# Root of the q/k head norm per projection tile, bias mask elsewhere, q and k transposes between early gate tiles

**Profile.** One profiled execution on the slowest core, in us unless ns is written; L12 is line 12 of the kernel. 1 busy time (PEld: TensorE's weight loads), 2 busy tenths in 40 slices (PEclk: granted clock), 3 DMA queues, 4 the chain that ended last, 5 costly groups with the idle time before them and its releaser, 6 DMA issues.

```text
span 1682.6 us, 22716 instructions
## 1 busy us (share of the span) xinstructions
PE 1631.4 (97%) x8581; PEld 1377.7 (82%) x8581; DVE 1297.7 (77%) x1130; ACT 1046.9 (62%) x923; POOL 80.4 (5%) x97
## 2 busy tenths in 40 slices
PE   6989999999998998999999999999999999999997
PEld 5878789999787877888888888888888888888886
DVE  4765685455676567888888888888888888888886
ACT  5445653333544565677777777777777777776774
POOL 4402000000140001000000000000000000000000
PEclk9999999999999999999999999999999999999999
DMA  9525355555452339799899899899899999999990
GB/s 300 191 91 110 119 173 191 184 182 194 153 197 86 103 104 371 266 368 371 324 370 369 324 366 371 321 373 368 320 374 352 335 372 340 349 374 326 364 335 27
DMA packets 222178, 454.66 MB, mean 270 GB/s; under 512 B 8576, under 2 KB 62368, under 8 KB 222112
## 3 DMA queue, kind: packets, MB, share of 16 engines
q1 hardware_dynamic: 220800, 450.95, 75.1%
q0 software_dynamic: 1024, 2.10, 1.0%
q10 hardware_dynamic: 288, 0.72, 0.1%
HBM read 452.69 MB, written 1.05 MB: 270 GB/s over the span
## 4 chain that ended last, share of the span: by engine, by line
PE 90%; DVE 5%; DMA 1%; POOL 1%; ACT 1%; issue 1%; SPq 0%; DVEq 0%; POOLq 0%
PE bank L1231 27%; PE bank L1232 27%; PE bank L1233 27%; PE bank L1267 2%; PE bank L1253 2%; PE bank L1463 2%; PE bank L1501 1%; DMA w_slot<-in_w_in 1%; DVE gate_area L917 1%; DVE w_slot_lo L383 1%; PE bank L1282 1%; PE bank L1544 1%; POOL head_rstd L582 1%; PE bank L1344 1%; DVE probT_area L894 1%
## 5 line engine op out<-in xcount | busy, mean ns | idle before, releaser
L383 DVE TENSOR_TENSOR w_slot_lo<-w_slot,w_hi 128x2048 fp32r<-128x2048 f32 (+1 forms) x429 | 966.6, 2262 | 214.2 <-ACT w_hi L376 213.2
L376 ACT CAST w_hi<-w_slot 128x2048 fp32r<-128x2048 f32 x429 | 816.3, 1905 | 318.7 <-PE bank L1233 306.2
L1231 PE MATMUL bank<-w_hi,a_hi 128*128 128x512 f32 x1208 | 478.6, 396 | 9.2 <-DVE a_lo L870 3.9
L1232 PE MATMUL bank<-w_slot_lo,a_hi 128*128 128x512 f32 x1208 | 475.9, 394 | 0.0
L1233 PE MATMUL bank<-w_hi,a_lo 128*128 128x512 f32 x1208 | 474.8, 393 | 0.0
L1231 PEld LDWEIGHTS bank<-w_hi,a_hi 128*128 128x128 f32 x1208 | 228.0, 189 | 59.8 <-DVE w_slot_lo L383 10.7
L1233 PEld LDWEIGHTS bank<-w_hi,a_lo 128*128 128x128 f32 x1208 | 227.5, 188 | 49.2
L1232 PEld LDWEIGHTS bank<-w_slot_lo,a_hi 128*128 128x128 f32 x1208 | 227.9, 189 | 47.0
L1232 PE MATMUL bank<-w_slot_lo,b_hi 128*128 128x512 f32 x448 | 175.8, 392 | 0.0
L1233 PE MATMUL bank<-w_hi,b_lo 128*128 128x512 f32 x448 | 175.4, 392 | 0.0
L1231 PE MATMUL bank<-w_hi,b_hi 128*128 128x512 f32 x448 | 175.3, 391 | 0.0
(11 more groups left out here) (158 smaller groups left out, 1380.8 us busy)
## 6 DMA issues: line engine op xcount, KB each, us to landing
w_slot<-in_moe_w_gu SPq DMA_DIRECT2D x224, 1024.0 KB, 5.3
w_slot<-in_moe_w_down SPq DMA_DIRECT2D x112, 1024.0 KB, 5.0
w_slot<-in_w_in SPq DMA_DIRECT2D x44, 1024.0 KB, 5.1
w_slot<-in_ffn_w_gu SPq DMA_DIRECT2D x22, 1024.0 KB, 5.0
w_slot<-in_ffn_w_down SPq DMA_DIRECT2D x11, 1024.0 KB, 5.0
w_slot<-in_w_out SPq DMA_DIRECT2D x8, 1024.0 KB, 5.1
w_slot<-in_w_branch SPq DMA_DIRECT2D x8, 768.0 KB, 4.5
bias_sb<-in_na_rpb POOLq DMA_DIRECT2D x32, 64.0 KB, 6.7
```

The costliest lines, as they stand in the source:

```text
L376: nc.scalar.copy(hi_slot[n % HI_RING][:, 0:WIDTH[n]], raw[:, 0:WIDTH[n]]).then_inc(hi_ready, 1)
L383: eng.tensor_tensor(lo, raw, hi, ALU.subtract).then_inc(lo_ready, 1)
L1231: nc.tensor.matmul(place, lhs[0], rhs[0], start=first, stop=False)
L1232: nc.tensor.matmul(place, lhs[0], rhs[1], start=False, stop=False)
```

**Old kernel.**

- time, median of 3 (lowest to highest): 1687.44 us (1686.67 to 1688.93)
- span of the profiled execution: 1682.6 us
- the profiled execution's own time: not recorded apart from its span
- busy: TensorE matmul, VectorE, ScalarE, GpSimd: 1631.4, 1297.7, 1046.9, 80.4 us
- chain that ended last, share of TensorE, VectorE, GpSimd: 90%, 5%, 1%
- mean granted TensorE clock: 0.993

**Computes.**

```python
for layer in range(DEPTH):                     # 2 layers; 16 q heads, 12 k heads, 64 wide
    h = rms_norm(x, norm_gains[layer, 0])
    proj = h @ w_in[layer]                     # q 1024 | k 768 | v 768 | gates 3072 columns
    ...
    qa = rms_norm(to_heads(q_all[..., :QA_W], NA_HEADS), qk[0, 0])
    ka = rms_norm(to_heads(k_all[..., :KA_W], NA_HEADS), qk[0, 1])
    oa = neighbourhood_attention(qa, ka, va, na_rpb[layer])    # learned bias + column mask
    qb = axial_rope(rms_norm(to_heads(...)), ang_row, ang_col)
    ob = gqa_attention(qb, kb, vb)
    qc = apply_rope(rms_norm(to_heads(...)), ang_1d)
    oc = dilated_attention(qc, kc, vc)
    ...
    merged = gt[:, :, 0] * ya + gt[:, :, 1] * yb + gt[:, :, 2] * yc     # gt = sigmoid(gate)
    x = x + merged @ w_out[layer]
    h2 = rms_norm(x, norm_gains[layer, 1])
    x = x + (swiglu(h2, ...) if layer % 2 == 0 else moe_swiglu(h2, ...))
```

**Patch.**

- GpSimd takes the root for each projection group of at most 8 heads (8, 8, 8, 4 heads; four steps in place of two) as soon as that group's two sums are there.
- The bias mask of layer 0 moves to behind the first of these steps; that of layer 1 moves into layer 0's feed-forward part.
- TensorE: two gate halves, the four transpose groups of q (waiting for q alone), a third gate half, the three groups that are left (waiting for k), and the fourth gate half, in place of four gate halves and then seven groups.
- Copies of the transposes: ScalarE takes groups 0 to 3 and 5, VectorE 4 and 6. ScalarE copies the second gate tile out after them.

```diff
@@ -108,6 +108,10 @@
 MASKED_TILES = [i for i, (u, g) in enumerate(SCORE_TILES) if UNITS[u][3] != "B"]
 QKT_PAIRS = QK_HEADS // 4
 QKT_BANKS = (6, 7, 2, 3)
+Q_PAIRS = Q_HEADS // 4
+QKT_DVE = [g for g in range(Q_PAIRS, QKT_PAIRS) if (g - Q_PAIRS) % 2 == 0]
+QKT_ACT = [g for g in range(QKT_PAIRS) if g not in QKT_DVE]
+HEAD_TILES = -(-QK_HEADS // 8)
 GATE_PAIRS = GATE_W // (2 * P)
 EARLY_PAIRS = 2
 
@@ -319,7 +323,7 @@
         tab_ready, bias_ready = sem("tab_ready"), sem("bias_ready")
         qk_ready = sem("qk_ready")
         qkT_done = sem("qkT_done")
-        qkT_ready = [sem("qkT_even_ready"), sem("qkT_odd_ready")]
+        qkT_ready = [sem("qkT_ready_dve"), sem("qkT_ready_act")]
         gate_copied = sem("gate_copied")
         score_done, score_masked = sem("score_done"), sem("score_masked")
         max_ready, exp_done = sem("max_ready"), sem("exp_done")
@@ -574,8 +578,9 @@
                     own(nc.gpsimd.tensor_scalar(first, first, second, EPS, ALU.add, ALU.add))
                     nc.gpsimd.tensor_tensor(rstd[:, b:b + 1], first, neg_half[:, 0:1], ALU.pow).then_inc(rstd_ready, 1)
 
-            def head_power(layer, lo, hi, pieces):
-                pool.wait_ge(ss_done, 8 * layer + pieces)
+            def head_power(layer, n):
+                lo, hi = 8 * n, min(8 * n + 8, QK_HEADS)
+                pool.wait_ge(ss_done, 8 * layer + 2 * n + 2)
                 v = ss[:, :, lo:hi]
                 own(nc.gpsimd.tensor_scalar(v, v, 1.0 / HEAD, EPS, ALU.mult, ALU.add))
                 half = neg_half[:, 0:BLOCKS * (hi - lo)].rearrange("p (b h) -> p b h", b=BLOCKS)
@@ -618,13 +623,17 @@
                 if layer == 0:
                     load_bias(0)
                 rope_tables(layer)
-                head_power(layer, 0, Q_HEADS, 4)
-                head_power(layer, Q_HEADS, QK_HEADS, 8)
-                bias_mask(layer)
+                for n in range(HEAD_TILES):
+                    head_power(layer, n)
+                    if layer == 0 and n == 0:
+                        bias_mask(0)
                 if layer + 1 < DEPTH:
                     pool.wait_ge(score_masked, len(MASKED_TILES) * (layer + 1))
                     load_bias(layer + 1)
                 norm_power(2 * layer + 1)
+                if layer + 1 < DEPTH:
+                    pool.wait_ge(ffn_act_ready, FFN_STEPS // 2)
+                    bias_mask(layer + 1)
 
 
             pool.wait_ge(gain_row_loaded, 16)
@@ -745,12 +754,14 @@
                     act.wait_ge(qk_ready, 4 * (layer + 1))
                     act.dma_start(qk_gain[:, :], gains_by_layer[layer + 1].partition_broadcast(P))\
                         .then_inc(qk_gain_loaded, 16)
-                for p in range(EARLY_PAIRS):
-                    gate_out(layer, p)
-                for g in range(1, QKT_PAIRS, 2):
+                gate_out(layer, 0)
+                for g in QKT_ACT:
+                    if g == Q_PAIRS + 1:
+                        split.dense(used(layer, "gate", EARLY_PAIRS - 1) + 1)
                     act.wait_ge(qkT_done, QKT_PAIRS * layer + g + 1)
                     nc.scalar.copy(qkT[:, 2 * g:2 * g + 2, :].rearrange("p c t -> p (c t)"),
                                    bank[QKT_BANKS[g % 4]][:, :]).then_inc(qkT_ready[1], 1)
+                gate_out(layer, 1)
                 for u in range(NU + 1):
                     if u:
                         probT_out(layer, u - 1)
@@ -904,7 +915,7 @@
                 return nc.vector.tensor_tensor(dst, ra, rb, ALU.add)
 
             def qk_norm_rope(layer, qk, splits_to):
-                dve.wait_ge(head_rstd_ready, 2 * layer + qk + 1)
+                dve.wait_ge(head_rstd_ready, HEAD_TILES * layer + (Q_HEADS // 8 if qk == 0 else HEAD_TILES))
                 dve.wait_ge(qkv_copied, QKV_TILES * layer + 4 * (qk + 1))
                 if qk == 0:
                     dve.wait_ge(tab_ready, layer + 1)
@@ -1026,7 +1037,7 @@
                 split.dense(used(layer, "qkv", QKV_TILES - 1) + 2)
                 qk_norm_rope(layer, 1, used(layer, "gate", 0) + 1)
                 split.dense(used(layer, "gate", EARLY_PAIRS - 1))
-                for g in range(0, QKT_PAIRS, 2):
+                for g in QKT_DVE:
                     dve.wait_ge(qkT_done, QKT_PAIRS * layer + g + 1)
                     nc.vector.tensor_copy(qkT[:, 2 * g:2 * g + 2, :].rearrange("p c t -> p (c t)"),
                                           bank[QKT_BANKS[g % 4]][:, :]).then_inc(qkT_ready[0], 1)
@@ -1330,22 +1341,26 @@
                     if j:
                         last.then_inc(w_used, 1)
 
-                for i in range(2 * EARLY_PAIRS):
-                    gates(i)
-                copied = [(QKT_PAIRS + 1) // 2 * layer, QKT_PAIRS // 2 * layer]
+                gates(0)
+                gates(1)
                 for g in range(QKT_PAIRS):
                     if g == 0:
+                        pe.wait_ge(qk_ready, 4 * layer + 2)
+                        pe.wait_ge(qkv_copied, QKV_TILES * layer + 8)
+                    if g == Q_PAIRS:
+                        gates(2)
                         pe.wait_ge(qk_ready, 4 * layer + 4)
-                        pe.wait_ge(qkv_copied, QKV_TILES * (layer + 1))
                     if g >= 4:
-                        pe.wait_ge(qkT_ready[g % 2], copied[g % 2] + g // 2 - 1)
+                        pe.wait_ge(qkT_ready[1], len(QKT_ACT) * layer + QKT_ACT.index(g - 4) + 1)
                     for c in range(2):
                         for b in range(BLOCKS):
                             last = nc.tensor.transpose(bank[QKT_BANKS[g % 4]][:, c * SEQ + b * P:c * SEQ + (b + 1) * P],
                                                        qk_sb[:, b, (2 * g + c) * P:(2 * g + c + 1) * P], ident)
                     last.then_inc(qkT_done, 1)
-                pe.wait_ge(qkT_ready[0], (QKT_PAIRS + 1) // 2 * (layer + 1))
-                pe.wait_ge(qkT_ready[1], QKT_PAIRS // 2 * (layer + 1))
+                gates(3)
+                pe.wait_ge(qkv_copied, QKV_TILES * (layer + 1))
+                pe.wait_ge(qkT_ready[0], len(QKT_DVE) * (layer + 1))
+                pe.wait_ge(qkT_ready[1], len(QKT_ACT) * (layer + 1))
                 for u in range(NU + 1):
                     if u:
                         prob_transposes(layer, u - 1)
```

**Predicted.** The prediction took TensorE to bound the kernel nearly throughout, except one hole per layer. Gains of about 6.2 us in layer 0 and 6.5 us in layer 1, given as 12.5 us, led to 1675 us, range 1671 to 1681.

**Effect.** New time over old: 0.9922, so faster.

The change made the kernel faster: 1675.49 us (median of 4 runs, 1670.84 to 1677.78) against 1688.18 us (4 runs, 1686.67 to 1689.44). The ratio is 0.9922, 95% interval 0.9907 to 0.9937.

A forecast was written before the change was run, and what follows sets the result against it.

The forecast's parts named there:

- That TensorE waits for k and the mask makes k late: Before the scores, each layer: TensorE idles 4.48 us in layer 0; GpSimd's 4.61 us mask shuts VectorE out of k's scaling.
- k 6 to 8 us earlier: Before layer 0's transposes: without the mask and with a smaller root, k is rotated 6 to 8 us earlier, at 83 to 85 us.
- That the new order closes the hole: Before the scores: TensorE needs k only after three gate halves and q's transposes, about 86 us, so its wait vanishes.
- 4 us for the transposes, held up by their copies until now: Before layer 0's scores: transposes alone need some 4 us of 10.4 us; the earlier 4.97 us included waits for copies.
- The prediction's sum: Both stretches before the scores: about 6.2 us gained in layer 0 and 6.5 us in layer 1, given as 12.5 us.
- That both gains reach the end: After the scores begin: TensorE's chain bounds the kernel again, so both layers' gains, 12.5 us, should reach the end.
- That the moved masks cost nothing: Projection and feed-forward part: masks may hold VectorE up to 4.6 us each, but weight tiles run ahead, so nothing charged.
- The way to the other side, that ScalarE's five copies come late: Late ScalarE copies, and masks blocking VectorE, stall about 9 us per layer, ending at 1693 us; chance of slower 0.03.

**Why the prediction was right, and where it was not.**

The forecast was 1675 us, within 1671 to 1681; measured were 1675.49. The main cause of the gain is that the bias mask left its place behind k's root. There it held VectorE off k's first scaling (5.38 us where the other block's took 0.97), k was rotated 4.4 us too late, and TensorE stood still for 4.5 us in each layer. With the rest of the change kept and only the mask put back behind k's root, the two stretches from the first early gate matmul to the scores grew by 10.1 of the 14.6 us that the change had won, and the kernel took 1685.54 us; with the mask moved alone, they shrank by 11.1 us, and the kernel took 1681.57 us against 1689.65 us before in the same series.

- **That TensorE waits for k and the mask makes k late:** right, shown by both of these runs. The trace agrees with a rule of the Trainium skill (SBUF — State Buffer, section "SBUF: two separate sides"): VectorE and GpSimd share a pair of ports as an exclusive lock, the first to start keeps it for its whole instruction, and an operation of VectorE with two SBUF inputs needs it against a GpSimd operation that reads SBUF. The mask started at 78.43 us and ran for 4.61 us, the scaling started at 78.49 us and took 4.4 us more than its own time. The other way round, in the feed-forward part, a subtraction that started at 317.50 us made the mask, recorded from 317.52 us, take 6.74 us.
- **k 6 to 8 us earlier:** right. k was rotated 16.1 us after the first gate matmul before (91.1 less 75.0 us) and 9.1 us after it now (86.7 less 77.6), 7.0 us earlier. With the mask moved alone it was 11.7 us, so the mask gave 4.4 us of this and the root by tile 2.5 us. On the clock of the trace k came at 86.7 us and not at 83 to 85, since the first gate matmul itself came 2.6 us later in the profiled run.
- **That the new order closes the hole:** this step failed. The prediction put k's arrival against the new order, "after three gate halves and q's transposes". But what closed the hole is k's earlier arrival: k arrives 9.1 us after the first gate matmul and four gate halves take 11.5 us, so the old order has no wait for k either. With the old order put back and the rest of the change kept, the stretches were only 1.2 us longer and the kernel took 1673.06 us, no more than with the new order. With the new order alone the kernel was slower than before, 1692.03 against 1689.65 us: the same wait came behind the third gate half, and the stretches were 1.0 us longer.
- **4 us for the transposes, held up by their copies until now:** mis-sized, and for a wrong reason. Done for q and for k apart they take 1.91 and 1.5 us, in one row with the old copies 3.22 us at a granted clock of 1.00. Before, they took 4.97 and 5.60 us at means of 0.66 and 0.58 (1.2 GHz at first, then 2.4 GHz) because TensorE had just stood still for 4.5 us. That is the rule of the Trainium skill (TensorE: Matmul & The Clock Gate, section "What's actually happening") that an idle TensorE falls to 1.2 GHz and sustained work brings 2.4 GHz back; the traces agree: with the new order alone, the transposes behind a wait of 7.27 us ran at 0.50 and the gate half after them at 0.94. Each layer's stretch therefore gained more than was forecast: 6.7 and 7.9 us against about 6.2 and 6.5. The prediction's sum has two small slips besides: 10.4 less 4 is 6.4 and not 6.2, and 6.2 and 6.5 make 12.7 and not 12.5.
- **That both gains reach the end:** only roughly, and the close hit of the sum owes something to chance. The stretches gave 14.6 us, the medians 12.7, and the traced run, the slowest of four, 6.9. The rest of the program took between 1638.2 and 1646.6 us in the traces of six kernels (before, changed, and four with parts of the change). Against before, the changed kernel's trace lost 2.6 us ahead of layer 0's gates, 1.4 us in layer 1's projection, 2.8 us in the later experts and 1.1 us behind the last one. Why is open: in the traces the rest is longer in the three kernels with the new order, but these pieces hold none of the instructions that the new order moved.
- **That the moved masks cost nothing:** right in the trace. Layer 0's mask stretched one subtraction from 2.29 to 6.54 us, and TensorE had no wait from 45 to 75 us; layer 1's mask at 317 us caused none at all.
- **The way to the other side, that ScalarE's five copies come late:** ScalarE's copies cost one wait of 0.35 us, in layer 0, where the prediction's rival had stalls of about 9 us per layer.

What the roots by tile are worth by themselves was not run alone. From two of the runs: with the mask moved and the old order, going from two root steps to four shortened the stretches from 33.30 to 31.03 us, 2.3 us in all (the mask of layer 0 stands a little differently in the two). The medians of these two differ by 8.5 us, 1681.57 and 1673.06; what the other 6 us are is not shown, as the ten runs with the mask alone spread over 14 us.

**What to carry to other kernels.**

When an instruction takes several times as long as its twin on the same data size (5.38 against 0.97 us here), look at what the engine that shares its ports (GpSimd for VectorE here) is doing in that moment, and move that work to a place where the held-up engine runs ahead. A reordering that is to hide a wait is worth trying only after the wait's own cause is gone: alone it moved the wait, and afterwards it brought 1.2 us in the stretches and nothing that shows in the times. Price a hole in TensorE's work with the slow matmuls behind it: here 4.5 us of waiting cost some 2 us more.

**What the hardware showed that was not expected.**

- The work behind a wait pays again. 28 transposes took 3.22 us at a granted clock of 1.00, 4.97 and 5.60 us at 0.66 and 0.58; 12 of them took 1.5 us at 1.00 in the changed kernel, and 2.79 us at 0.50 with the new order alone, after a wait of 7.27 us.
- GpSimd's root seems not to shrink with its size: 128x24 took 6.08 us in the kernel before, and in the changed kernel 128x8 still 3.55 us, 128x16 4.97, 2.91 and 3.08 us. But the long ones began while VectorE subtracted one SBUF tile from another. The 128x8 root started at 74.97 us and ended 1.5 us after the subtraction's end at 77.03 us; the 128x24 root started at 72.37 us and ended 4.0 us after 74.42 us; the 4.97 us one ended 2.8 us after 38.43 us. An estimate from these ends is 1.5, 2.9 and 4.0 us for 8, 16 and 24 columns, so the root does shrink, and VectorE's subtractions hold k's root up by some 2 us in both kernels. The scaling ahead of it took 0.20 us in one place and 2.17 us beside a subtraction. None of this was tried by itself.
- The later experts have two rates at the same granted clock of 1.00: 124.60 us each, from the second on, in the traces of the kernel before, of the one with the mask moved alone and of the changed one with the mask put back; 124.99 us in the changed kernel, in the one with the new order alone and in the changed one with the old order put back. Over the seven experts from the second on that is 2.7 us. No part of the change splits the six kernels this way, and the cause is open.
